# Reading the moving tiles of an fp32r product as two halves in turn

### What does this kernel compute?

```python
def _swiglu(x, w_gate, w_up, w_down):
    return (jax.nn.silu(x @ w_gate) * (x @ w_up)) @ w_down
...
        x = x + 0.5 * _swiglu(_rmsnorm(x, ffn1_norm[l]), ffn1_w_gate[l], ffn1_w_up[l], ffn1_w_down[l])
        y, cv, C, n, m = _mixer(_rmsnorm(x, mix_norm[l]), conv0[l], C0[l], n0[l], m0[l], w_in[l],
...
        x = x + y
        x = x + 0.5 * _swiglu(_rmsnorm(x, ffn2_norm[l]), ffn2_w_gate[l], ffn2_w_up[l], ffn2_w_down[l])
...
    return _rmsnorm(x, final_norm), jnp.stack(convs), jnp.stack(Cs), jnp.stack(ns), jnp.stack(ms)
```

### Which lines change?

Every split tile of 352 tokens is stored with its 176 even tokens ahead of its 176 odd ones. ScalarE and VectorE read their sources at a step of two elements and write the two halves in a row. The products read the first element of the first half, the first of the second half, the second of the first half, and so on, so the columns reach PSUM in the order of the tokens, as before. The weights are untouched. The other places that write a split tile (the first and the inner norms, the mixer's output) are changed in the same manner as those shown.

```diff
+def stored(ap):
+    return ap.rearrange("p (a n) -> p a n", a=2)
+def by_parity(ap):
+    return ap.rearrange("p (n a) -> p a n", a=2)
+def streamed(ap):
+    return ap.rearrange("p (a n) -> p n a", a=2)
...
     def low(i):
         dve.wait_ge(sh.norm_high, i + 1)
-        dve.tensor_tensor(sh.in_lo[:, i % KT, block_columns(n % BLOCKS)], sh.norm.normed[:, i % 3, :],
-                          sh.in_hi[:, i % KT, block_columns(n % BLOCKS)].bitcast(FP32), ALU.subtract
+        dve.tensor_tensor(stored(sh.in_lo[:, i % KT, block_columns(n % BLOCKS)]), by_parity(sh.norm.normed[:, i % 3, :]),
+                          stored(sh.in_hi[:, i % KT, block_columns(n % BLOCKS)].bitcast(FP32)), ALU.subtract
                           ).then_inc(sh.norm_low, 1)
...
+    in_hi, in_lo = streamed(in_hi), streamed(in_lo)
     pe.matmul(out, w_hi, in_hi, start=first, stop=False)
...
-                act.activation(h_hi[:, j, :], hidden[:, j, :], ACT.Copy).then_inc(s.hidden_high, 1)
+                act.activation(stored(h_hi[:, j, :]), by_parity(hidden[:, j, :]), ACT.Copy).then_inc(s.hidden_high, 1)
...
-                dve.tensor_tensor(h_lo[:, j, :], hidden[:, j, :], h_hi[:, j, :].bitcast(FP32),
+                dve.tensor_tensor(stored(h_lo[:, j, :]), by_parity(hidden[:, j, :]), stored(h_hi[:, j, :].bitcast(FP32)),
                                   ALU.subtract).then_inc(s.hidden_low, 1)
```

More of the change, by code:

```diff
@@ L193, in norm_split_act @@
         act.wait_ge(sh.scaled, i + 1)
-        act.activation(sh.in_hi[:, k, block_columns(n % BLOCKS)], sh.norm.normed[:, i % 3, :], ACT.Copy
+        act.activation(stored(sh.in_hi[:, k, block_columns(n % BLOCKS)]), by_parity(sh.norm.normed[:, i % 3, :]), ACT.Copy
                        ).then_inc(sh.norm_high, 1)
 def products(pe, out, w_hi, w_lo, in_hi, in_lo, first=True, last=True, low_ready=None):
+    in_hi, in_lo = streamed(in_hi), streamed(in_lo)
     pe.matmul(out, w_hi, in_hi, start=first, stop=False)
@@ L753, in low_half @@
         dve.wait_ge(high, i + 1)
-        dve.tensor_tensor(sh.in_lo[:, k, block_columns(b)], normed[:, i % 3, :],
-                          sh.in_hi[:, k, block_columns(b)].bitcast(FP32), ALU.subtract).then_inc(low, 1)
+        dve.tensor_tensor(stored(sh.in_lo[:, k, block_columns(b)]), by_parity(normed[:, i % 3, :]),
+                          stored(sh.in_hi[:, k, block_columns(b)].bitcast(FP32)), ALU.subtract).then_inc(low, 1)
     def high_half(act, b, k):
@@ L759, in high_half @@
         act.wait_ge(scaled, i + 1)
-        act.activation(sh.in_hi[:, k, block_columns(b)], normed[:, i % 3, :], ACT.Copy).then_inc(high, 1)
+        act.activation(stored(sh.in_hi[:, k, block_columns(b)]), by_parity(normed[:, i % 3, :]), ACT.Copy
+                       ).then_inc(high, 1)
     def raw_dve(dve, t, half=0):
@@ L797, in _ @@
             dve.wait_ge(high, k + 1)
-            dve.scalar_tensor_tensor(sh.in_lo[:, k, block_columns(0)], bank[k][:, 0:BLK],
+            dve.scalar_tensor_tensor(stored(sh.in_lo[:, k, block_columns(0)]), by_parity(bank[k][:, 0:BLK]),
                                      sh.vectors[:, V_FFN1 + k:V_FFN1 + k + 1],
-                                     sh.in_hi[:, k, block_columns(0)].bitcast(FP32), ALU.mult, ALU.subtract
+                                     stored(sh.in_hi[:, k, block_columns(0)].bitcast(FP32)), ALU.mult, ALU.subtract
                                      ).then_inc(low, 1)
@@ L846, in _ @@
             act.wait_ge(scaled, k + 1)
-            act.activation(sh.in_hi[:, k, block_columns(0)], bank[k][:, 0:BLK], ACT.Copy,
+            act.activation(stored(sh.in_hi[:, k, block_columns(0)]), by_parity(bank[k][:, 0:BLK]), ACT.Copy,
                            scale=sh.vectors[:, V_FFN1 + k:V_FFN1 + k + 1]).then_inc(high, 1)
@@ L1191, in mix_high @@
         for k in ks:
-            act.activation(sh.in_hi[:, k, block_columns(b)], mixed(k, b), ACT.Copy).then_inc(o.mix_high, 1)
+            act.activation(stored(sh.in_hi[:, k, block_columns(b)]), by_parity(mixed(k, b)), ACT.Copy
+                           ).then_inc(o.mix_high, 1)
     def mix_low(dve, b, ks):
@@ L1196, in mix_low @@
             dve.wait_ge(o.mix_high, high_count[b, k])
-            dve.tensor_tensor(sh.in_lo[:, k, block_columns(b)], mixed(k, b),
-                              sh.in_hi[:, k, block_columns(b)].bitcast(FP32), ALU.subtract).then_inc(o.mix_low, 1)
+            dve.tensor_tensor(stored(sh.in_lo[:, k, block_columns(b)]), by_parity(mixed(k, b)),
+                              stored(sh.in_hi[:, k, block_columns(b)].bitcast(FP32)), ALU.subtract).then_inc(o.mix_low, 1)
     def add(dve, b, d):
```

### Where does the old version spend its time?

How to read it: one execution, slowest core, us unless ns; L and a number is a source line. 1 busy time by engine, 2 the same in 40 slices (tenths; PEclk the granted TensorE clock), 3 DMA queues, 4 the chain that set the end, 5 groups by cost and what they waited for, 6 DMA issues and landing times.

```text
span 2003.3 us, 31119 instructions
## 1 busy us (share of the span) xinstructions
PE 1985.9 (99%) x12577; PEld 1974.0 (99%) x12577; DVE 885.3 (44%) x1536; ACT 492.1 (25%) x883; POOL 98.0 (5%) x156
## 2 busy tenths in 40 slices
PE   8999999999999999999999999999999999999998
PEld 8999999999999999999999999999999999999998
DVE  6523433433333338512677865434333333343244
ACT  5311210221121124333444523202211221111022
POOL 1000000000000013100000032000000000000001
PEclk9999999999999999999999999999999999999999
DMA  6102201220121012211111322012201210120102
GB/s 213 44 20 63 63 21 42 63 63 21 42 63 56 7 51 70 77 42 43 33 32 62 112 67 64 22 43 63 63 21 42 63 57 7 61 63 21 52 1 87
DMA packets 144178, 105.10 MB, mean 52 GB/s; under 512 B 6376, under 2 KB 136248, under 8 KB 144120
## 3 DMA queue, kind: packets, MB, share of 16 engines
q1 hardware_dynamic: 144032, 104.27, 17.0%
q10 hardware_dynamic: 88, 0.02, 0.0%
HBM read 95.36 MB, written 8.92 MB: 52 GB/s over the span
## 4 chain that ended last, share of the span: by engine, by line
PE 98%; DVE 1%; ACT 0%; DMA 0%; SPq 0%; issue 0%; POOL 0%; DVEq 0%
PE bank L202 31%; PE bank L207 30%; PE bank L208 30%; PE bank L206 1%; PE bank L204 1%; PE bank L2101 0%; PE bank L2100 0%; PE bank L2103 0%; PE bank L2087 0%; PE bank L662 0%; PE bank L924 0%; DMA vector_rows<-in_cache_conv 0%; PE bank L2130 0%; PE bank L669 0%; PE bank L2067 0%; PE bank L143 0%
## 5 line engine op out<-in xcount | busy, mean ns | idle before, releaser
L202 PE MATMUL bank<-in_hi,w_hi 128*128 128x352 f32 x2256 | 735.7, 326 | 1.3 <-DVE in_lo L1197 0.8
L208 PE MATMUL bank<-in_hi,w_lo 128*128 128x352 f32 x2256 | 723.8, 321 | 0.0
L207 PE MATMUL bank<-in_lo,w_hi 128*128 128x352 f32 x2256 | 723.7, 321 | 0.0
L202 PEld LDWEIGHTS bank<-in_hi,w_hi 128*128 128x128 f32 x2256 | 423.8, 188 | 3.9 <-DVE in_lo L1197 1.1
L207 PEld LDWEIGHTS bank<-in_lo,w_hi 128*128 128x128 f32 x2256 | 424.7, 188 | 1.2
L208 PEld LDWEIGHTS bank<-in_hi,w_lo 128*128 128x128 f32 x2256 | 423.5, 188 | 0.0
L407 DVE TENSOR_TENSOR ffn_hidden<-ffn_silu,bank 128x352 f32<-128x352 f32 x132 | 68.8, 521 | 656.9 <-PE bank L208 577.6
L202 PE MATMUL bank<-ffn_hidden_hi,ffn_w_hi_more 128*128 128x352 f32 x1056 | 340.7, 323 | 0.7 <-DVE x L418 0.7
L418 DVE SCALAR_TENSOR_TENSOR x<-bank,x 128x352 f32<-128x352 f32 x528 | 266.4, 524 | 154.2 <-PE bank L208 107.0
L207 PE MATMUL bank<-ffn_hidden_lo,ffn_w_hi_more 128*128 128x352 f32 x924 | 296.6, 321 | 0.0
L208 PE MATMUL bank<-ffn_hidden_hi,ffn_w_lo_more 128*128 128x352 f32 x924 | 296.6, 321 | 0.0
(11 more groups left out here) (224 smaller groups left out, 1477.6 us busy)
## 6 DMA issues: line engine op xcount, KB each, us to landing
raw<-in_ffn_w_gate SPq DMA_DIRECT2D x44, 512.0 KB, 3.9
ffn_raw_more<-in_ffn_w_down SPq DMA_DIRECT2D x44, 512.0 KB, 5.2
raw<-in_w_in SPq DMA_DIRECT2D x24, 512.0 KB, 3.9
raw<-in_ffn_w_up SPq DMA_DIRECT2D x22, 512.0 KB, 5.0
ffn_raw_more<-in_ffn_w_up SPq DMA_DIRECT2D x22, 512.0 KB, 5.2
x_parked<-x SPq DMA_DIRECT2D x3, 1408.0 KB, 5.6
x<-x_parked SPq DMA_DIRECT2D x3, 1408.0 KB, 10.9
raw<-in_w_out SPq DMA_DIRECT2D x8, 512.0 KB, 4.4
```

Of the source, the lines that this page charges most:

```text
L202: pe.matmul(out, w_hi, in_hi, start=first, stop=False)
L207: pe.matmul(out, w_hi, in_lo, start=False, stop=False)
L208: return pe.matmul(out, w_lo, in_hi, start=False, stop=last)
```

### How long did it take before?

| What | Value |
|---|---|
| Time, three runs | 2004.03 us (2003.4 to 2007.42) |
| Profiled execution, span | 2003.3 us |
| TensorE busy | 1985.9 us (99%), 12,577 matmuls |
| of them fp32r products of 352 columns | 11,880 (3,960 calls of three) |
| VectorE busy, ScalarE busy | 885.3 us (44%), 492.1 us (25%) |
| GpSimd busy | 98.0 us (5%) |
| Chain of waits that ended last | TensorE 98%, VectorE 1% |
| Granted TensorE clock, mean | 0.998 of full speed |

### Faster or slower?

The kernel now needs 5.6% less time.

The changed kernel takes 1892.1 us (median of four runs, 1890.98 to 1894.86) where the kernel before takes 2004.68 us (2003.4 to 2007.42 in the four runs it is compared with). The ratio is 0.9438, interval 0.9425 to 0.9452: 5.6% faster, 112.6 us.

A forecast was written before the change was run, and what follows sets the result against it. The prediction took TensorE to bound the kernel from end to end, with 11,880 products at 157.7 ns nearly all its work. No term was added for the likeliest time, 2004 us; the range was 1,890 to 3,760 us.

The forecast's parts named there:

- the likeliest case: Moving read on TensorE: one address fetched per cycle whatever the step, so no change, 2004 us; chance of same 0.36.
- The longer splits: Splits on ScalarE (498 ns) and VectorE (525 ns), sources read at 8 bytes: even a few tens of ns more fall off the path.
- TensorE takes a column per cycle and leaves about 11 ns between two products: Products on TensorE: 157.7 ns each, of which 352 columns alone at 2.4 GHz are 146.7 ns.
- The branch that the 11 ns come from the read of neighbouring columns and vanish: Moving read on TensorE: 11,880 x 11.0 ns = 131 us go, giving 1,873 us; chance of faster 0.28.
- The slow branch: Moving read on TensorE: two halves in turn halve its rate, 146.7 ns more per product, 3,747 us; chance of slower 0.36.

### Why was the prediction wrong about the likeliest case?

**What held.** TensorE was taken as the limit from end to end, and 11,880 products as its work, so that any ns of a product counts 11,880 times. That is what happened: a product went from 157.7 to 147.9 ns, and 9.8 ns x 11,880 = 116 us, against a measured gain of 112.6 us. The longer splits (the instructions that part a tile into its high and low half) were placed off the path. They are: ScalarE's split of a hidden tile grew from 498 to 531 ns, and with the products' read order changed alone, splits as before, the kernel took 1892.06 us, against 1892.1 us for the whole change.

**What failed.** The prediction said: "If TensorE fetches one address per cycle whatever the step, nothing changes: 2004 us", and took that as likeliest, no change. The step that failed is the reading on which that rests, that "TensorE takes a column per cycle and leaves about 11 ns between two products". The read does depend on the order. With the even columns read in a row and then the odd ones, a product cost 308.6 ns and the kernel 3822.99 us; with two halves in turn it cost 147.9 ns. The prediction had read the plain 157.7 ns as 146.7 ns of columns at 2.4 GHz and 11 ns left between products, and no row told whether those 11 ns belong to a fixed start or to the read. Nearly all of them hang on the read order: 9.8 of 11 ns went. The branch that the 11 ns come from the read of neighbouring columns and vanish ("131 us go: 1,873 us") had the mechanism in outline, was too large by 1.2 ns a product, and got the smaller weight. Its reason, that neighbours follow each other, does not hold: with two halves in turn, each read at a step of two, columns that follow each other lie 704 bytes apart as well, and the kernel took 1978.09 us, only 26.6 us below the plain order. The range, drawn wide for the slow side, reached the time by 2 us at its low end. That is luck: a faster kernel had a chance of 0.28, the lowest of the three.

**The other side.** The slow branch was a read that lives on several columns out of one fetch, so that two halves in turn halve its rate: 3,747 us. Halving does exist, but not for this order. It came near with the even columns in a row and then the odd ones, at 3822.99 us.

**The main cause.** A product took 9.8 ns less because its 352 moving columns are read in another order: 157.7 ns in plain order, 147.9 ns as two halves in turn, 6% less. The read alone, with nothing else changed, gave the whole gain (1892.06 us). The weight loads are not what set the pace, since a load took 188 ns before and 189 ns after. Split the stream of columns into two sequences that alternate, every first and every second column. The step within each sequence orders six of the eight orders tried; the two that jump at every column do not fit it in size:

| Order of the columns | Step in each sequence | ns a product | Kernel, us |
|---|---|---|---|
| two halves in turn (the change) | 4 bytes | 147.9 | 1892.1 |
| 0, 4, 1, 5, 2, 6, 3, 7 within each 8 | 4 bytes, 20 after every four | 148.1 | 1892.7 |
| halves in turn, each at a step of two | 8 bytes | 155.8 | 1978.09 |
| plain (before) | 8 bytes | 157.7 | 2004.68 |
| plain in quarters of 88 | 8 bytes | 159.7 | 2025.94 |
| four quarters in turn | jumps at every column | 185.5 | 2330.96 |
| pairs from two halves in turn | jumps at every column | 224.2 | 2792.76 |
| even columns, then odd | 16 bytes | 308.6 | 3822.99 |

The three rows at 8 bytes lie within 4 ns of each other, though one has successors 704 bytes apart and two have them 4 bytes apart. The two rows at 4 bytes agree within 0.2 ns, though their successors lie 704 bytes and at most 16 bytes apart. So distance of successors is not the cause, and neither is a pattern of several levels, which in quarters cost 1% by itself.

The Trainium skill (SBUF — State Buffer, the note on cachelines) says that SBUF has 16-byte lines, that consecutive accesses to one line run at full rate, that two hits on a line are needed to cover the memory's latency, and that strides of up to 4 fp32 are free. Applied to the whole stream, the measurements contradict it: two halves in turn change the line at every column and are the fastest order, and a stride of 2 fp32 nearly doubles the product. Applied to each of the two sequences, and with tiles taken to start on a line, it puts the rows in the right order: four hits in a row on a line at 147.9 ns, two at 157.7 ns, one at 308.6 ns. Its two hits were not enough for the full rate, though: they left 9.8 ns.

**What stays open.** That TensorE fetches with two interleaved readers is an inference from the order of these times; no trace shows the readers. It does not give the sizes of the two jumping orders. There each column of a sequence lies some 700 bytes from the one before, so they should cost at least as much as the step of 16 bytes (308.6 ns), and they cost 185.5 and 224.2 ns. Both come back close to an earlier column after one jump, which the even columns in a row do not do; whether that is why was not tried. Nor was it tried whether the 9.8 ns grow with the number of columns or fall once to each product.

### What carries over to other kernels?

When TensorE is busy all the time at a full granted clock and products still start later than their columns explain (here 157.7 ns for 146.7 ns), the read order of the moving tile is a candidate, not only the start of a product. For fp32r tiles like these (352 columns; no other width was tried), arrange storage so that every first and every second column each run through SBUF at the smallest step; an order within groups of eight gave as much as two halves, and a plain step of two must be avoided. A one-line change of the read alone, whatever it does to the order of the results, measures this before any writer is touched.

### What was not expected of the hardware?

- An fp32r product of 352 columns read in plain order is not at TensorE's best rate: 157.7 ns, against 147.9 ns in the better order, at the same granted clock of 1.00.
- A step of 8 bytes between successive moving columns costs 1.91 times the kernel's time (308.6 ns a product), while going 704 bytes forth and 700 back at every column gave the shortest product, 147.9 ns.
- ScalarE's split of a hidden tile took 531 ns instead of 498 ns with its SBUF source read at 8 bytes and its result written as two halves. The eight splits that read a PSUM bank, changed in the same manner, took 572 ns before and 570 ns after, which points to the read of SBUF. VectorE paid nothing for a hidden tile, 525 ns both times.
